# Tokens on the partitions for most products of a two-layer decoder trunk in float32

**Profile.** One profiled execution on the slowest core, in us unless ns is written; L12 is line 12 of the kernel. 1 busy time (PEld: TensorE's weight loads), 2 busy tenths in 40 slices (PEclk: granted clock), 3 DMA queues, 4 the chain that ended last, 5 costly groups with the idle time before them and its releaser, 6 DMA issues.

```text
span 3055.3 us, 53409 instructions
## 1 busy us (share of the span) xinstructions
PE 2979.1 (98%) x24224; PEld 2955.6 (97%) x24224; DVE 1790.1 (59%) x1740; ACT 1291.9 (42%) x1350; POOL 118.3 (4%) x50
## 2 busy tenths in 40 slices
PE   8999999998999999999899999999989999999997
PEld 8989999998999999999899999999979999999997
DVE  6876555554755555555578665555556555555555
ACT  5344344344444343444443444334444434344434
POOL 1000000001100000000110000000011000000001
PEclk9999999999999999999999999999989999999999
DMA  6544545544445544544444445554534554545553
GB/s 246 180 167 159 184 179 183 187 170 165 154 178 193 180 180 188 185 180 185 147 158 178 168 160 176 192 185 179 182 136 166 193 180 180 190 183 180 180 192 112
DMA packets 74675, 539.07 MB, mean 176 GB/s; under 512 B 8272, under 2 KB 8272, under 8 KB 9808
## 3 DMA queue, kind: packets, MB, share of 16 engines
q1 hardware_dynamic: 74304, 535.33, 48.1%
q10 hardware_dynamic: 144, 0.33, 0.0%
HBM read 533.53 MB, written 2.10 MB: 175 GB/s over the span
## 4 chain that ended last, share of the span: by engine, by line
PE 97%; DVE 1%; issue 1%; DVEq 0%; ACT 0%; DMA 0%; SPq 0%; ACTq 0%
PE ps L921 31%; PE ps L923 31%; PE ps L924 31%; PE ps L1029 1%; PE ps L1031 1%; PE ps L1032 1%; PE ps L969 0%; DVE h_lo L578 0%; DVE w_lo L524 0%; DVEq L600 0%; DVE x_res L595 0%; PE ps L987 0%; PE ps L1011 0%; PE ps L997 0%; PE ps L944 0%
## 5 line engine op out<-in xcount | busy, mean ns | idle before, releaser
L524 DVE TENSOR_TENSOR w_lo<-raw,w_hi 128x1024 fp32r<-128x1024 f32 x1011 | 1260.5, 1264 | 1105.7 <-ACT w_hi L296 1095.0
L296 ACT ACTIVATE w_hi<-raw 128x1024 fp32r<-128x1024 f32 x1011 | 1058.8, 1058 | 1353.1 <-PE ps L924 1313.0
L921 PE MATMUL ps<-h_hi,w_hi 128*128 128x256 f32 x4736 | 1347.5, 285 | 54.2 <-issue 40.4
L923 PE MATMUL ps<-h_lo,w_hi 128*128 128x256 f32 x4736 | 1344.5, 284 | 0.0
L924 PE MATMUL ps<-h_hi,w_lo 128*128 128x256 f32 x4736 | 1344.3, 284 | 0.0
L921 PEld LDWEIGHTS ps<-h_hi,w_hi 128*128 128x128 f32 x4736 | 913.8, 193 | 55.9 <-issue 55.1
L923 PEld LDWEIGHTS ps<-h_lo,w_hi 128*128 128x128 f32 x4736 | 913.8, 193 | 0.2
L924 PEld LDWEIGHTS ps<-h_hi,w_lo 128*128 128x128 f32 x4736 | 913.6, 193 | 0.0
L921 PE MATMUL ps<-mid_hi,w_hi 128*128 128x256 f32 x2560 | 724.5, 283 | 0.0
L923 PE MATMUL ps<-mid_lo,w_hi 128*128 128x256 f32 x2560 | 724.5, 283 | 0.0
L924 PE MATMUL ps<-mid_hi,w_lo 128*128 128x256 f32 x2560 | 724.5, 283 | 0.0
(11 more groups left out here) (123 smaller groups left out, 1513.8 us busy)
## 6 DMA issues: line engine op xcount, KB each, us to landing
raw<-w_stream SPq DMA_DIRECT2D x505, 1024.0 KB, 4.8
x_res<-x_in SPq DMA_DIRECT2D x4, 512.0 KB, 10.5
y_out<-x_res SPq DMA_DIRECT2D x4, 512.0 KB, 2.6
raw<-w_stream SPq DMA_DIRECT2D x2, 512.0 KB, 6.9
consts<-consts_in SPq DMA_DIRECT2D x1, 513.0 KB, 10.6
par_all<-params_in ACTq DMA_DIRECT2D x1, 318.0 KB, 5.3
```

What stands on the lines that cost most here:

```text
L296: act.activation(w_hi[:, m % 4, :], raw[:, m // 2, m % 2 * HALF:(m % 2 + 1) * HALF], ACT.Copy).then_inc(hi_ready, 1)
L524: dve.tensor_tensor(w_lo[:, m % 4, :], raw[:, m // 2, m % 2 * HALF:(m % 2 + 1) * HALF], w_hi[:, m % 4, :].bitcast(F32), ALU.subtract).then ...
L921: pe.matmul(o, w_hi[w], hi[:, t, :], start=first and kk == 0 and i % 2 == 0, stop=False, skip_group_check=True)
L923: pe.matmul(o, w_hi[w], lo[:, t, :], start=False, stop=False, skip_group_check=True)
```

**Timings so far.**

| what | before |
|---|---|
| time, median of 3 (lowest to highest) | 3054.86 us (3052.99 to 3057.81) |
| the profiled execution's time | 3057.09 us |
| its span | 3055.3 us |
| TensorE matmul busy | 2979.1 us (98%), 24224 instructions |
| TensorE weight load busy | 2955.6 us (97%) |
| VectorE busy | 1790.1 us (59%) |
| ScalarE busy | 1291.9 us (42%) |
| GpSimd busy | 118.3 us (4%) |
| TensorE idle before L921, all of it | 54.2 us |
| chain that ended last, TensorE's share | 97% |
| HBM | 175 GB/s over the span |

**Reference program.**

```python
for l in range(DEPTH):                                   # DEPTH = 2
    h = rms_norm(x, ln_mix_pre[l])
    proj = h @ w_in[l]                                   # q k v, B C u, glu, gate logits
    ya = (sc_b * causal_dwconv(sc_c * sc_u, conv_a_w[l])) @ proj_a[l]
    yb = stick_breaking_attention(q, k, v) @ proj_b[l]   # 8 heads of 128
    yc = silu(layer_norm(causal_dwconv(cf_a * sigmoid(cf_g), conv_c_w[l]) + b)) @ proj_c[l]
    g_a, g_b, g_c = split(sigmoid(gate_logits), 3)
    x = x + rms_norm((g_a * ya + g_b * yb + g_c * yc) @ w_o[l], ln_mix_post[l])
    h = rms_norm(x, ln_mlp_pre[l])
    f = square(relu(h @ w_up[l])) @ w_down[l]            # 2048 -> 8192 -> 2048
    x = x + rms_norm(f, ln_mlp_post[l])
```

**Change tried.** 54 of a layer's 63 rounds now hold the activations still (128 tokens by 128 features) and move 512 columns of weights past them; the nine that remain are the two of glu, four of q and k, and three of the short convolution. The outputs of these rounds have tokens on the partitions. `x` and `y` lie that way too, and the sums of squares of the four norms are taken along the free axis by ScalarE's accumulating Square; GpSimd has no work left. Where an output is the next product's stationary operand it is turned: eight 128x128 fp32 transposes by TensorE per group of 512 features (`turn`), for the mixed branches (4 groups a layer), for the MLP's middle (16 groups a layer), and for `x` after each residual but the last (4 groups a time, three times in all). The gains after the products come as a 1 MB tile that holds one row for all partitions.

```diff
+def buffer_of(r):
+
+    if r < MIX:
+        return r % 2
+    if r < OUT:
+        return ((r - MIX) % 4 + 1) % 2
+    return (r - OUT + 1) % 2
+
+
...
-        x = at("x_res", [P, NT, T], F32, region(16 * KB))
+        x = at("x_res", [P, 2, D], F32, region(16 * KB))
...
+        def turned(i):
+
+            return buf(2 + i).rearrange("p (i t) -> p i t", t=T)
 
...
-        @block.gpsimd
-        def _(pool):
-
-            pool.sem_inc(sum_ready, 1)
-            pool.sem_inc(x_last_ready, 1)
-
-            def sum_groups(first, groups=NG):
-
-                for n in range(1, groups):
-                    pool.wait_ge(squares_ready, first + (n + 1))
-                    s = pool.tensor_tensor(slot[:, 0, :], slot[:, 0, :], slot[:, n, :], ALU.add)
-                    if n < groups - 1:
-                        pool.drain()
-                s.then_inc(sum_ready, 1)
-
-            def scale_y(n):
-                ys = y[:, n * GT:(n + 1) * GT, :]
-                pool.tensor_tensor(ys, ys, rstd[:, 0:T].unsqueeze(1).to_broadcast([P, GT, T]),
-                                   ALU.mult).then_inc(y_scaled, 1)
-
...
+            def gained(norm, n, gains):
+
+                act.wait_ge(x_turned, (norm - 1) * NG + n + 1)
+                for i in range(GT):
+                    t = n * GT + i
+                    s = act.activation(h_hi[:, t, :], turned(n % 2)[:, i, :], ACT.Copy,
+                                       scale=par_all[:, gains + t:gains + t + 1])
+                    if i % 2:
+                        s.then_inc(h_hi_ready, 1)
+
+            def pre_squares(norm):
+
+                if norm:
+                    act.wait_ge(x_ready, norm * NG)
+                else:
+                    act.wait_ge(x_rows_landed, 16)
+                    act.wait_ge(h_ready, 2 * NG)
+                for t in range(2):
+                    act.activation(y[:, t, :], x[:, t, :], ACT.Square, accum_out=ssq_pre[:, t:t + 1])
+                act.drain().then_inc(pre_squared, 1)
+                act.wait_ge(consts_landed, 16)
+                act.activation(rstd_pre[:], ssq_pre[:], ACT.Ln, scale=1.0 / D,
+                               bias=consts[:, C_RMS_EPS:C_RMS_EPS + 1])
+                act.drain()
+                act.activation(rstd_pre[:], rstd_pre[:], ACT.Exp, scale=-0.5).then_inc(pre_guess, 1)
+
+            def post_squares(sub, n, source):
+
+                for t in range(2):
+                    act.activation(junk[:, t, :], source[:, t, :], ACT.Square,
+                                       accum_out=ssq_post[:, t, n:n + 1])
+                act.drain().then_inc(post_squared, 1)
+
+            def post_rstd(sub):
+
+                act.wait_ge(part_ready, sub + 1)
+                for t in range(2):
+                    act.activation(rstd_post[:, t:t + 1], ssq_post[:, t, NG - 1:NG], ACT.Ln, scale=1.0 / D,
+                                   bias=part[:, t:t + 1])
+                act.drain()
+                act.activation(rstd_post[:], rstd_post[:], ACT.Exp, scale=-0.5).then_inc(post_guess, 1)
 
...
+                def relu(quarter, n):
+                    r = MLP + 2 * NG * quarter + n
+                    b = buffer_of(r)
+                    full(l, r)
+                    act.wait_ge(pre_ready, 2 * l + 2)
+                    for t in range(2):
+                        s = act.activation(slot[:, 2 * (n % 2), t * GF:(t + 1) * GF], ps[:, 2 * b + t, :], ACT.Relu,
+                                           scale=rstd_square[:, t:t + 1])
+                    s.then_inc(relu_ready, 1)
+
+                def f_hi(quarter, n):
+                    act.wait_ge(f_turned, 16 * l + NG * quarter + n + 1)
+                    act.activation(mid_hi[:, n * GT:(n + 1) * GT, :], turned(n % 2), ACT.Copy).then_inc(f_hi_ready, 1)
+
...
+            def gained_lo(norm, n, gains):
 
                 for half in range(2):
-                    ys = y[:, 2 * half:2 * half + 2, :]
-                    dve.tensor_tensor(ys, ys, rstd[:, 0:T].unsqueeze(1).to_broadcast([P, 2, T]), ALU.mult)
-                    dve.drain()
-                    xs = x[:, 2 * half:2 * half + 2, :]
-                    dve.tensor_tensor(xs, xs, ys, ALU.add).then_inc(x_ready, 1)
+                    dve.wait_ge(h_hi_ready, 8 * norm + 2 * n + half + 1)
+                    for i in range(2 * half, 2 * half + 2):
+                        t = n * GT + i
+                        s = dve.scalar_tensor_tensor(h_lo[:, t, :], turned(n % 2)[:, i, :],
+                                                     par_all[:, gains + t:gains + t + 1],
+                                                     h_hi[:, t, :].bitcast(F32), ALU.mult, ALU.subtract)
+                    s.then_inc(h_ready, 1)
+
+            def residual(n):
+
+                for t in range(2):
+                    s = dve.scalar_tensor_tensor(x[:, t, n * GF:(n + 1) * GF], y[:, t, n * GF:(n + 1) * GF],
+                                                 rstd_post[:, t:t + 1], x[:, t, n * GF:(n + 1) * GF],
+                                                 ALU.mult, ALU.add)
+                s.then_inc(x_ready, 1)
+
...
+                post_norm(2 * l)
+
+                residual(0)
+                residual(1)
+                gained_lo(2 * l + 1, 0, par + G_MLP_PRE)
+                residual(2)
+                gained_lo(2 * l + 1, 1, par + G_MLP_PRE)
+                residual(3)
+
...
+                def square(quarter, n):
+                    b = buffer_of(MLP + 2 * NG * quarter + n)
+                    dve.wait_ge(relu_ready, 16 * l + NG * quarter + n + 1)
+                    dve.scalar_tensor_tensor(slot[:, 2 * (n % 2) + 1, :], buf(b), 0.0, slot[:, 2 * (n % 2), :],
+                                             ALU.max, ALU.mult).then_inc(buf_free[b], 1)
+                    dve.drain().then_inc(f_float, 1)
+
+                def f_lo(quarter, n):
+                    dve.wait_ge(f_hi_ready, 16 * l + NG * quarter + n + 1)
+                    members = (slice(None), slice(n * GT, (n + 1) * GT), slice(None))
+                    lo(mid_lo[members], turned(n % 2), mid_hi[members]).then_inc(f_ready, 1)
+
...
+            def token_chunk(n, b, hi, lo, tile0, first, last, h_before=None):
+
+                for kk in range(KK):
+                    if kk % 2 == 0:
+                        if h_before is not None:
+                            pe.wait_ge(h_ready, h_before + (kk // 2 + 1))
+                        pe.wait_ge(lo_ready, 2 * n + (kk // 2 + 1))
+                    w = weights(n, kk, 0, GF)
+                    for t in range(2):
+                        a = (slice(None), tile0 + kk, slice(t * P, (t + 1) * P))
+                        o = ps[:, 2 * b + t, :]
+                        pe.matmul(o, hi[a], w_hi[w], start=first and kk == 0, stop=False, skip_group_check=True)
+                        pe.matmul(o, hi[a], w_lo[w], start=False, stop=False, skip_group_check=True)
+                        s = pe.matmul(o, lo[a], w_hi[w], start=False, stop=last and kk == KK - 1,
+                                      skip_group_check=True)
+                    if kk % 2:
+                        s.then_inc(half_used, 1)
+
...
+            def turn(source, i, done):
+
+                for f in range(GT):
+                    for t in range(2):
+                        s = pe.transpose(turned(i)[:, f, t * P:(t + 1) * P], source(f, t), consts[:, C_ID:C_ID + P])
+                s.then_inc(done, 1)
+
+            def turn_x(norm, g):
+
+                pe.wait_ge(x_ready, (norm - 1) * NG + g + 1)
+                if g >= 2:
+                    pe.wait_ge(h_ready, 8 * norm + 2 * (g - 1))
+                turn(lambda f, t: x[:, t, g * GF + f * P:g * GF + (f + 1) * P], g % 2, x_turned)
+
...
-            def norm_before(l, sums):
-
-                pe.wait_ge(consts_landed, 16)
-                pe.wait_ge(sum_ready, 7 * l + (sums + 1))
-                for i in range(GT):
-                    pe.matmul(stat[:, 0:T], consts[:, C_RMS:C_RMS + P], slot[:, 0, i * T:(i + 1) * T],
-                              start=i == 0, stop=False, skip_group_check=True)
-                for t in range(2):
-                    for i in range(GT):
-                        s = pe.matmul(stat[:, T + t:T + t + 1], slot[:, 0, i * T + t * P:i * T + (t + 1) * P],
-                                      consts[:, C_RMS:C_RMS + 1], start=False, stop=i == GT - 1,
-                                      skip_group_check=True)
-                s.then_inc(stat_full, 1)
-
-            def norm_after(l, sums, squared):
-
-                pe.wait_ge(sum_ready, 7 * l + (sums + 1))
-                for n in (0, NG - 1):
-                    if n:
-                        pe.wait_ge(squares_ready, l * 28 + squared)
-                    for i in range(GT):
-                        s = pe.matmul(stat[:, 0:T], consts[:, C_RMS:C_RMS + P], slot[:, n, i * T:(i + 1) * T],
-                                      start=n == 0 and i == 0, stop=n > 0 and i == GT - 1)
```

(240 more changed lines are left out.)

668 lines of the change are left out of this document (266 added, 402 removed).

**Forecast.** It took TensorE, 98% busy, to bound the kernel. From 3055 us it took 131 (longer moves), added 62 (transposes), and took 27 (sums), 5 (inner norms) and 11 (tail): 2943 us, 8 times in 10 between 2905 and 2985 us.

**Effect.** Change in run time: -4.2%.

The kernel takes 2928.44 us (2928.31 to 2928.74, four runs) against 3056.11 us (3052.99 to 3057.81, four runs): a ratio of 0.9583, 95% interval 0.9567 to 0.96, 127.7 us less. The profiled execution took 2928.56 us, its span is 2926.8 us.

What follows compares the result with a forecast made beforehand.

Steps and rivals of the forecast that it cites:

- TensorE alone decides: Whole kernel: TensorE is 98% busy and never pauses in the 708.60 us MLP stretch, so its product cost decides.
- VectorE and ScalarE have room: MLP stretch: the splits tolerate an extra task of about 3 us on either engine within 8 us of lead.
- 131 us for the longer moves: 104 rounds over both layers: 512-column form saves 0.315 us a chunk, 1.26 us a round, 131 us in all.
- 62 us for the transposes: 416 added fp32 transposes on TensorE, taken at 0.15 us each, cost 62 us.
- half, which it named and did not take: Transposes: a transposing pass may need about half the passes of a product, which takes 0.22 us; 0.15 us taken.
- 5 us for the inner norms: Three inner norms: shorter chain in place of TensorE's 14.85 us wait, less splits held up; 5 us saved overall.
- chain of 10 us: Inner norms: squares, root, one residual group, two turned groups and gains, perhaps 10 us.
- 5 us of splits held up: First round after an inner norm: turning groups 2 and 3 inside it holds the splits up about 5 us.
- 27 us for the sums: Norms: sums removed from TensorE, 3.45 us four times and about 3.4 us four times, save 27 us.
- 11 us for the tail: Tail of 25 us after the last down product: loses its sums and separate scaling of y, perhaps 11 us saved.
- one way to end slower: Transposes stall products around them by over 3 us a group and norms grow longer; slower by over 0.2%: chance 0.03.
- 3085 us: Whole kernel: time given for the slower case, with stalled products around transposes and longer norms.

Runs made afterwards that it cites:

- 128-column kernel: Every product of 512 columns in the token rounds made as four of 128 columns, against the changed kernel: 5321.07 us (one run).

**Why the prediction was right, and which of its terms were off.**

**Main cause.** The time fell by 127.7 us (3056.11 to 2928.44) because 104 of 126 rounds move 512 columns behind each weight load in place of 256. A product pays its columns at 2.4 GHz and about 13.5 ns on top: 256 columns took 120 ns from start to start (106.7 for the columns), 512 took 227 ns (213.3); why it is 13.5 ns was not tested. Half as many products for the same work save 13 ns for each 512 columns, 1.26 us a round, 131 us in all. With each move of 512 cut in two again and all else of the change kept, the kernel took 3064.87 us, 136.4 us more (that run also cut the four rounds that make `v`, which had the long form before). It is not the choice of the operand that stands still that pays, but the length of the move that this choice allows: there are 256 tokens and 512 columns of weights.

**The rest of the change is about even.** The run with cut moves was 7.9 us above the kernel before (ratio 1.0028, 1.0016 to 1.004), and 5 us of that are its four `v` rounds. So the new layout without the longer moves costs about 3 us. Its transposes (51 us) are paid by the norms: 26 us of sums gone from TensorE, 13 us less waiting, 11.5 us less tail.

**Point by point.**

- The prediction said that TensorE alone decides and that VectorE and ScalarE have room. Right: no wait appears in the MLP of layer 0, 242.88 us of 242.88 busy, VectorE at 52% and ScalarE at 44%.
- It took 131 us for the longer moves, from two windows of the trace before. Right: a round of the MLP takes 21.79 us, where it took 23.04 us.
- It took 62 us for the transposes, at 0.15 us each, between the 0.22 us of a plain fp32 product and half of it. This term was too large: they took 109 ns each, 51 us with the three pairs of groups that ran at the low clock. Issued as plain products they made the kernel 46.9 us slower (2975.32 us). So half, which it named and did not take, was the right one.
- It took 5 us for the inner norms: a chain of 10 us and 5 us of splits held up. At a middle norm the chain was 8.6 us and the hold-up 5.1 us, near what it said; but the waiting over all three inner norms fell by 13 us (44.7 to 31.5 us). This term was too small, and the step that failed is the counting: the chain of 10 us holds two turned groups, whose transposes stand in the 62 us already. They took 10.6 us at the three norms. Less these, the saving of 13.2 us is 2.6 us, which is what the 5 us should be held against.
- It took 27 us for the sums and 11 us for the tail. Measured: 26 us, and 11.5 us (24.9 to 13.4 us).
- It named one way to end slower, products stalled by more than 3 us around each group of transposes, and put 3085 us to it. No such stall is there: from one group to the next it is 22.66 us, a round of 21.79 us and 0.87 us for the eight transposes. The 3085 us do not follow from its terms either: 52 groups at 3 us on top of 2943 us make 3099 us.
- The two mis-sized terms point the same way, 11 and 8 us, and so did not cancel. The sum was made from the span before (3055 us), so it stands against the span after, 2926.8 us: 16 us too high. The 3 us between 19 and 16 are a term that it left out (0.9 us for spreading `rstd`), small differences of the others, and 1.5 us that the account of the two traces does not assign.

**The size rule as measured.** In a row of its own kind an fp32r product of 256 or 512 columns costs its columns plus about 13.5 ns, and one of 128 columns costs 111 ns, 44 ns over that sum. One of 320 and one of 192 columns together took 257 ns; 133.3 + 13.5 for the first and a floor of 111 ns for the second make 258. Had products below 256 columns run at half the rate, that kernel would have taken 3760 us or more; it took 3243.6 us. So a floor near 111 ns fits all of them, though how a pair divides its 257 ns is not shown. One-column fp32 passes of the kernel before took 105 ns each; that a weight load sets the floor was argued from this and not tested by itself. The Trainium skill (TensorE: Matmul & The Clock Gate, section Back-to-back issue gap) gives N/2.4 + 2.5 ns for a product by itself, which makes an estimate of 109 and 216 ns at 256 and 512 columns; these traces have 120 and 227. For a sustained stream with loads it gives about 81 ns at 128 columns; here it was 111 ns. In both the measurement decides for float32 operands in fp32r.

**What to carry to other kernels.**

Where TensorE never pauses, price a product by the distance of starts at its own size, from any stretch of the trace that already has that size; it was good here to 0.1%. Hold still the operand that leaves the longer move (here 512 columns), and keep moves at 256 or more: at 128 columns a product took 111 ns where its columns and 13.5 ns make 67, and a round of such moves costs nearly twice as much. Before the layout is changed for it, add up what must be turned (0.87 us for 256 tokens by 512 features in fp32, all of it on TensorE's path) and look at what the new layout removes elsewhere; here the two were about equal. When work that has a term of its own also lies in a chain that is compared with an old wait, take it out of one of the two.

**What the runs showed of the hardware.**

- In the stream of 128-column products TensorE stayed at a granted clock of 0.50 (1.2 GHz) for 199 us behind the wait at the middle norm of layer 1, though it was busy for 195 us of them, and for 64 us behind the middle norm of layer 0. In the kernel with 512-column moves the low stretch behind the first wait at such a norm (4.7 us) was over by the second product after the 16 transposes; behind the last wait (4.0 us) it was over after 4.9 us, 12 products (window: us, TensorE busy, granted clock, DMA share, GB/s):

```profile
750.50:755.40 4.90, 4.90 (x12) 0.50 0.51 194
755.40:760.00 4.60, 4.60 (x22) 1.00 0.30 100
```

  In the long stretch of the 128-column kernel three more groups of eight transposes, behind the pair that opens it, ran without a change; the clock was up again right behind the next. In the stretch of 64 us it was up behind the first. Behind the norm between the layers, where the next products have 256 columns in this kernel too, it was at full 5.7 us after the last wait. What raises the clock was not tested.
- The pair of turned groups that follows the first wait at each inner norm runs at the low level too (window: us, TensorE busy, granted clock):

```profile
728.31:731.82 3.51, 3.51 (x16) 0.54 0.00 0
732.17:737.86 5.69, 5.69 (x26) 1.00 0.02 3
```

  16 transposes took 3.51 us, and at full clock 1.75 us. The engine had waited 4.74 us just before. That is about 1.8 us at each of three norms.
- Before the change, VectorE and GpSimd scaled parts of `y` at the same time. Six of VectorE's eight passes over 512 columns of it, those that ran beside GpSimd for most of their time, took 2.6 to 2.9 us, the other two 0.7 us (ns, shortest, median and longest):

```profile
L586 DVE TENSOR_TENSOR y_sub<-y_sub,rstd x8: 679/2828/2876, 755.3 to 3043.1; 128x512 f32<-128x512 f32 x8
```

  The shortest, 679 ns, is one that no GpSimd instruction overlaps. After the change, with GpSimd idle, the residual over 512 columns took 745 ns. The Trainium skill (SBUF — State Buffer, section SBUF: two separate sides) says that VectorE with two SBUF inputs and GpSimd hold one pair of ports in turn, each for a whole instruction; the rows agree, as a pass of 679 ns became 2.8 us beside GpSimd instructions of 2.3 to 2.8 us, but no run here moved this part alone.
